# Triangular inverses on all four 64x64 tiles of the array; four embedding tiles moved into the group norm

## The edit

In `invert` every matmul carries a tile position. The half product now comes from rows 0-63 into output partitions 64-127 and from rows 64-127 into 0-63, so that it lies on the other half of the partitions than its matrix. Of the second products the one for `inv` stays on its half (rows and columns alike), the one for `inv_t` crosses back. For that, `inv`'s first level is made from a transposition on the crossed tiles as well. The half product of job j and the second products of job j-2 are interleaved block by block, and one semaphore (`made`) counts the iterations. In the layers, the projection's first four tiles and the embedding's input are loaded into `h` during the chunk loop, multiplied during the group norm, copied by ScalarE into `embedded` (in `raw`), and used from there; the norm's wait takes tiles 4 to 6, the gate projection the last.

```diff
@@ -937,49 +937,45 @@
         sb = lambda name, shape: buffer(nc, stack, name, shape)
         half = sb("half", [P, 2, blocks, CH])
         eye = M.c("ident2").unsqueeze(1).broadcast_to([P, blocks, CH])
-        with phase(nc, eyes=0, lt_ready=0, t_ready=0, half_ready=0, half_copied=0, product=0, product_used=0, dve=0) as (block, s):
-            def pairs():
-                for b in range(blocks):
-                    for rows in (slice(0, HD), slice(HD, P)):
-                        yield b, rows
-
-            def second(pe, job):
-                g = job % groups
-                pe.wait_ge(s["half_copied"], job + 1)
-                if job >= 2:
-                    pe.wait_ge(s["product_used"], job - 1)
-                for b, rows in pairs():
-                    y = half[rows, job % 2, b, :]
-                    if job < 4 * groups:
-                        nc.tensor.matmul(bank(4 + job % 2)[rows, b, :], y, inv[rows, g, b, :], start=True, stop=True)
-                    last = nc.tensor.matmul(bank(6 + job % 2)[rows, b, :], inv[rows, g, b, :], y, start=True, stop=True)
-                last.then_inc(s["product"], 1)
+        with phase(nc, eyes=0, lt_ready=0, t_ready=0, half_copied=0, made=0, product_used=0, dve=0) as (block, s):
+            halves = ((0, slice(0, HD)), (HD, slice(HD, P)))
+            here_there = (halves, halves[::-1])
 
             @block.tensor
             def _(pe):
+                def mm(out, lhs, rhs, row, col):
+                    return nc.tensor.matmul(out, lhs, rhs, start=True, stop=True, tile_position=(row, col))
 
                 for g in range(groups):
                     if g >= 2:
                         pe.wait_ge(s["t_ready"], g - 1)
-                    for b, rows in pairs():
-                        last = nc.tensor.matmul(bank(g % 2)[rows, b, :], lower[rows, g, b, :],
-                                                M.c("ident2")[rows, :], start=True, stop=True)
+                    for b in range(blocks):
+                        for row, here in halves:
+                            mm(bank(g % 2)[here, b, :], lower[here, g, b, :], M.c("ident2")[here, :], row, row)
+                        for (row, here), (col, there) in zip(*here_there):
+                            last = mm(bank(4 + g % 2)[there, b, :], M.c("ident2")[here, :], lower[here, g, b, :], row, col)
                     last.then_inc(s["lt_ready"], 1)
-                job = 0
-                for lv in range(1, 6):
-                    for g in range(groups):
-
-                        pe.wait_ge(s["t_ready"], lv * groups - groups + g + 1)
-                        if job >= 2:
-                            pe.wait_ge(s["half_copied"], job - 1)
-                        for b, rows in pairs():
-                            last = nc.tensor.matmul(bank(2 + job % 2)[rows, b, :], lower[rows, g, b, :],
-                                                    inv_t[rows, g, b, :], start=True, stop=True)
-                        last.then_inc(s["half_ready"], 1)
-                        job += 1
-                        if job >= 2:
-                            second(pe, job - 2)
-                second(pe, job - 1)
+                for job in range(5 * groups + 2):
+                    g, k, old, og = job % groups, job % 2, job - 2, (job - 2) % groups
+                    if job < 5 * groups:
+                        pe.wait_ge(s["t_ready"], job + 1)
+                    if old >= 0:
+                        pe.wait_ge(s["half_copied"], old + 1)
+                    if old == 0:
+                        pe.wait_ge(s["t_ready"], groups)
+                    if old >= 2:
+                        pe.wait_ge(s["product_used"], old - 1)
+                    for b in range(blocks):
+                        if job < 5 * groups:
+                            for (row, here), (col, there) in zip(*here_there):
+                                last = mm(bank(2 + k)[there, b, :], lower[here, g, b, :], inv_t[here, g, b, :], row, col)
+                        if 0 <= old < 4 * groups:
+                            for row, here in halves:
+                                mm(bank(4 + k)[here, b, :], half[here, k, b, :], inv[here, og, b, :], row, row)
+                        if old >= 0:
+                            for (row, here), (col, there) in zip(*here_there):
+                                last = mm(bank(6 + k)[there, b, :], inv[here, og, b, :], half[here, k, b, :], row, col)
+                    last.then_inc(s["made"], 1)
 
             @block.scalar
             def _(act):
@@ -987,9 +983,7 @@
                     nc.scalar.activation(inv[:, g], eye, ACT.Copy).then_inc(s["eyes"], 1)
                     nc.scalar.activation(inv_t[:, g], eye, ACT.Copy).then_inc(s["eyes"], 1)
                 for job in range(5 * groups):
-                    act.wait_ge(s["half_ready"], job + 1)
-                    if job >= 2:
-                        act.wait_ge(s["product"], job - 1)
+                    act.wait_ge(s["made"], job + 1)
                     nc.scalar.activation(half[:, job % 2], bank(2 + job % 2), ACT.Copy,
                                          ).then_inc(s["half_copied"], 1)
 
@@ -998,13 +992,13 @@
                 own = Own(dve, s["dve"])
                 for g in range(groups):
                     dve.wait_ge(s["eyes"], 2 * g + 2)
-                    own.mark(nc.vector.copy_predicated(view(inv[:, g]), mask(0, 0), view(lower[:, g])))
                     dve.wait_ge(s["lt_ready"], g + 1)
+                    own.mark(nc.vector.copy_predicated(view(inv[:, g]), mask(0, 0), view(bank(4 + g % 2))))
                     own.step(nc.vector.copy_predicated(view(inv_t[:, g]), mask(0, 1), view(bank(g % 2))))
                     dve.sem_inc(s["t_ready"], 1)
                 for job in range(5 * groups):
                     lv, g = 1 + job // groups, job % groups
-                    dve.wait_ge(s["product"], job + 1)
+                    dve.wait_ge(s["made"], job + 3)
                     k = job % 2
                     if lv < 5:
                         own.mark(nc.vector.copy_predicated(view(inv[:, g]), mask(lv, 0), view(bank(4 + k))))
@@ -1180,7 +1174,7 @@
 EARLY_OUT = 4
 
 
-def rwkv_branch(nc, M, x, h, y, raw, z, dg, maxima, sums, up, w_gate, w_out, col):
+def rwkv_branch(nc, M, x, h, y, raw, z, dg, maxima, sums, up, w_gate, w_out, w_proj, p_layer, embedded, col):
 
     ps = M.ps
     with ExitStack() as outer:
@@ -1188,6 +1182,8 @@
         at, bt, kt_, bonus = (sb(x, [P, RP, S]) for x in ("rw_a", "rw_b", "rw_k", "bonus"))
         end_decay = sb("end_decay", [P, RP, NCH])
         r, k, v = z[:, R_R:R_R + 3, :], z[:, R_K:R_K + 3, :], z[:, R_V:R_V + 3, :]
+        proj = h[:, 0:BEFORE // 2, :].rearrange("p u n -> p (u n)").rearrange("p (j k c) -> p j k c", j=BEFORE, k=2)
+        emb = h[:, 2:4, :]
         add = lambda j: (w_out(j)[:, RP:KT, :], lambda dve, made: nc.vector.tensor_tensor(x[:, j, :], made, x[:, j, :], ALU.add))
 
         with ExitStack() as stack:
@@ -1257,12 +1253,15 @@
                                   sbt("side_ring", [P, 3, KT - RP, P]), 3, (5, 6, 7))
             state, xs, sa = sbt("state", [P, 2, RP, HD]), sbt("xs", [P, 2, RP, CH]), sbt("sa", [P, 2, RP, CH])
             with phase(nc, zeroed=0, x_made=0, x_ready=0, sa_made=0, sa_ready=0, state_made=0, state_ready=0,
-                       y_made=0, y_ready=0, dve=0, **SideProjection.SEMAPHORES) as (block, s):
+                       y_made=0, y_ready=0, embed_landed=0, dve=0, **SideProjection.SEMAPHORES) as (block, s):
                 side.attach(s)
 
                 @block.sync
                 def _(sp):
                     side.load(sp)
+                    sp.dma_start(proj, w_proj[:, 0:BEFORE]).then_inc(s["embed_landed"], 16)
+                    sp.dma_start(emb, p_layer).then_inc(s["embed_landed"], 16)
+                    sp.wait_ge(s["embed_landed"], 32)
 
                 rows2 = (slice(0, HD), slice(HD, P))
                 part = lambda i: ps[:, i, 0:RP * CH].rearrange("p (j t) -> p j t", j=RP)
@@ -1333,18 +1332,27 @@
             sbt = lambda name, shape: buffer(nc, stack, name, shape)
             sq, rstd = sbt("sq", [P, RP, S]), sbt("rstd", [P, S])
             yr = y[:, 0:RP, :]
-            with phase(nc, mean_made=0, squared=0, var_made=0, inv_ready=0, root=0, spread=0, dve=0) as (block, s):
+            with phase(nc, mean_made=0, squared=0, var_made=0, inv_ready=0, root=0, spread=0, embed_made=0, embed_kept=0, dve=0) as (block, s):
                 @block.tensor
                 def _(pe):
                     for j in range(RP):
                         nc.tensor.matmul(ps[:, j, :], M.c("head_ones"), y[:, j, :], start=True, stop=True).then_inc(s["mean_made"], 1)
+
+                    def embed(j):
+                        for k in range(2):
+                            last = nc.tensor.matmul(ps[:, 4 + j, :], proj[:, j, k, :], emb[:, k, :], start=(k == 0), stop=(k == 1))
```

(32 more changed lines are left out.)

## The program it belongs to

```python
def rwkv7_branch(z, ...):          # per step, computed in chunks of 64 by the kernel
    sa = jnp.einsum('bhvk,bhk->bhv', state, -kk_t)
    state = (state * w_t[:, :, None, :] + sa[..., None] * (kk_t * a_t)[:, :, None, :]
             + v_t[..., None] * k_t[:, :, None, :])
    ...
    y = ((y - mean) * lax.rsqrt(var + GN_EPS)).reshape(B, S, RWKV_WIDTH) * ln_g + ln_b
    return (y + bonus) * jax.nn.silu(g)

def first_block(x, p, ...):
    for i in range(DEPTH):         # DEPTH = 2
        ...
        x = x + y @ w_out[i]
        gate = jax.nn.sigmoid(rms_norm(x, ple_norm_g[i]) @ ple_w_gate[i])
        x = x + gate * (p[i] @ ple_w_proj[i])      # p[i]: 512 x 256, ple_w_proj: 256 x 1024
    return rms_norm(x, final_norm_g)

def gated_delta_chunked(q, k, v, beta, g):         # second block, 2 directions x 8 heads x 8 chunks of 64
    L = jnp.where(strict, jnp.einsum('bhncd,bhnsd->bhncs', kb, k) * decay, 0.0)
    T = lax.linalg.triangular_solve(eye + L, eye, left_side=True, lower=True, unit_diagonal=True)
    ...
```

## Baseline

| | us |
|---|---|
| median of 3 runs | 2568.02 (2566.93 to 2571.86) |
| the profiled execution | 2569.66, span 2567.9 |
| TensorE (PE) busy | 2294.8, 89% of the span |
| weight loads (PEld) busy | 1224.1 |
| VectorE (DVE) busy | 957.9 |
| ScalarE (ACT) busy | 465.7 |
| mean granted TensorE clock | 0.942 of full speed |

### Profiler output for the unedited kernel

One profiled execution on the slowest core, in us unless ns is written; L12 is line 12 of the kernel. 1 busy time (PEld: TensorE's weight loads), 2 busy tenths in 40 slices (PEclk: granted clock), 3 DMA queues, 4 the chain that ended last, 5 costly groups with the idle time before them and its releaser, 6 DMA issues. The chain is left out here.

```text
span 2567.9 us, 44035 instructions
## 1 busy us (share of the span) xinstructions
PE 2294.8 (89%) x18641; PEld 1224.1 (48%) x18641; DVE 957.9 (37%) x1752; ACT 465.7 (18%) x916; POOL 230.3 (9%) x181
## 2 busy tenths in 40 slices
PE   7989989969898998986998977899979979999998
PEld 3543438624363343953444433598724444444442
DVE  1057785232116767523124551454320251111112
ACT  1021432010102143201122331432110110000000
POOL 0021300000011220000004530500000000000000
PEclk9999989989898999998988987999989989999999
DMA  4234010021314401002101001100032549999997
GB/s 149 68 140 164 9 45 4 23 82 33 103 52 172 139 10 37 4 23 90 60 24 66 33 25 53 47 4 20 19 107 82 231 163 403 421 422 422 422 422 301
DMA packets 60406, 327.05 MB, mean 127 GB/s; under 512 B 6976, under 2 KB 9536, under 8 KB 31168
## 3 DMA queue, kind: packets, MB, share of 16 engines
q1 hardware_dynamic: 60224, 324.45, 32.7%
HBM read 318.92 MB, written 4.72 MB: 126 GB/s over the span
## 5 line engine op out<-in xcount | busy, mean ns | idle before, releaser
L420 PE MATMUL ps<-store,side_ring 128*128 128x512 f32 x784 | 398.8, 631 | 16.4 <-DMA side_ring<-in_w_rwkv 6.6
L2381 PE MATMUL ps<-expert_ring,xe 128*64 128x512 f32 x1024 | 224.8, 597 | 2.8 <-DVE back L2490 1.7
L420 PEld LDWEIGHTS ps<-store,side_ring 128*128 128x128 f32 x784 | 136.9, 195 | 172.7 <-issue 148.7
L333 PE MATMUL ps<-store,side_ring 128*128 128x512 f32 x384 | 169.6, 605 | 1.9 <-DVE store L299 1.9
L2381 PEld LDWEIGHTS ps<-expert_ring,xe 128*64 128x64 f32 x1024 | 73.3, 138 | 150.9 <-issue 148.8
L333 PEld LDWEIGHTS ps<-store,side_ring 128*128 128x128 f32 x384 | 74.5, 195 | 95.9 <-issue 93.6
L2409 PE MATMUL ps<-expert_ring,store 128*64 128x512 f32 x512 | 113.1, 600 | 1.4 <-DVE store L2466 1.4
L1467 PE MATMUL ps<-store,weight_ring 128*128 128x512 f32 x256 | 112.0, 593 | 1.9 <-DVE store L299 1.9
L2151 PE MATMUL ps<-store,expert_ring 128*128 128x512 f32 x224 | 99.7, 608 | 10.9 <-DMA expert_ring<-in_w_merge 10.9
L420 PE MATMUL ps<-store 128*128 128x512 f32 x160 | 80.6, 658 | 19.5 <-DMA store<-in_w_merge 19.0
L2438 ACT ACTIVATE store<-ps 128x1024 f32<-128x1024 f32 x16 | 16.4, 1025 | 419.3 <-PE ps L2381 419.3
(11 more groups left out here) (421 smaller groups left out, 3842.5 us busy)
## 6 DMA issues: line engine op xcount, KB each, us to landing
expert_ring<-in_w_expert SPq DMA_DIRECT2D x192, 1024.0 KB, 16.5
mixed<-in_w_ada SPq DMA_DIRECT2D x24, 1024.0 KB, 4.8
side_ring<-in_w_attn SPq DMA_DIRECT2D x32, 512.0 KB, 3.6
side_ring<-in_w_rwkv SPq DMA_DIRECT2D x20, 512.0 KB, 4.1
weight_ring<-in_ple_gate SPq DMA_DIRECT2D x16, 512.0 KB, 4.3
side_ring<-in_w_conv SPq DMA_DIRECT2D x12, 512.0 KB, 3.4
store<-in_w_merge SPq DMA_DIRECT2D x10, 512.0 KB, 4.5
expert_ring<-in_w_merge SPq DMA_DIRECT2D x3, 1536.0 KB, 7.0
```

Source lines behind the costliest of these rows:

```text
L333: last = nc.tensor.matmul(ps[:, u, :], ring[:, u, k, :], src[:, k, :], start=(k == 0), stop=(k == kt - 1))
L420: ins = self.nc.tensor.matmul(self.ps[:, self.banks[j % banks], :], self.ring[:, j % self.slots, k, :], self.src[:, k, :], start=(k == 0), ...
L2381: last = nc.tensor.matmul(ps[w, 2 * ep + half, :], xe[:, ep, k, :], ring[:, unit % SLOTS, k2, S * half:S * half + S], start=(k == 0), stop ...
```

## Measured

The kernel needs nearly the same time, 0.41% less.

The changed kernel takes 2556.7 us (median of 8 runs, 2551.96 to 2564.7) beside 2568.12 us of the kernel before: a ratio of 0.9959, 95% interval 0.9947 to 0.9971. That is 11.4 us faster; 54 us had been forecast. The profiled execution took 2554.81 us. One run of the kernel before (8089.25 us), and in the experiments one with half the columns (2604.74 us), stand far above the rest, and the ratios leave them out.

A forecast was written before the change was run, and what follows sets the result against it. The prediction took TensorE to bound the three inverse stages. About 50 us from the straight products and 5 us from the embedding, forecast as 54 us in all, led from 2568.12 to 2514 us, range 2503 to 2562.

The forecast's parts named there:

- The pace of four tiles: Delta net inverse: with overlapping tiles at 117 ns a product, a job takes 1.87 us instead of 2.80.
- The step that failed: Three inverse stages: crossed tiles set the pace, 233 ns a block instead of 350, removing the straight products' time, 50 us.
- forecast gain of 50 us: Inverses: straight products' time removed, 30 us in the delta net and 11 us in each layer, less a little.
- Tiles that hold each other up: Inverses, slower case: a tenth more for each of 3,136 products costs 18 us, 2581 us; chance 0.08.
- The rival: Inverses: no more than one record each 29 ns issued, pace kept, only the embedding gains; 2563 us, chance 0.3.
- The embedding: Layers: four tiles moved from gate stage into group norm's reciprocal wait, 3.5 us a layer; 5 us after the deduction.
- forecast of up to 0.9: Group norm: moved embedding work ahead of the variance costs up to 0.9 us, deducted from the embedding's gain.
- the larger term: Three inverse stages: removing the straight products' time by overlapping tiles, 50 us in all.
- the smaller one: Layers: embedding's four tiles moved from the gate stage into the group norm, 5 us.

## Looking back

### Why the prediction missed the size

**The pace of four tiles was right, and did not decide.** The prediction took a tile as busy 117 ns for a product, let the crossed tiles (input and output on different partition halves) set the pace and arrived at 1.87 us a job in the delta net for 2.80. Undisturbed jobs of the changed kernel take that: the masked copies of one begin 1714.12 - 1712.25 = 1.87 us after those of the job before. The tiles do overlap; 128 records pass in 2.53 us, 20 ns each, where two tiles needed 29.

**The step that failed is that the crossed tiles, TensorE's arithmetic, would set the pace of the inverse, which was to give 50 us.** Main cause: the changed inverse is bounded by the supply of TensorE's instructions. After every 256 instructions, some 127 matmul records and their weight loads, TensorE stands idle for 0.6 to 1.3 us with "issue" as the only releaser (it waits for nothing that the profile shows), and for each such stretch the instruction queue brings one packet of 16 KB. 22 stretches took 1758.14 - 1677.74 = 80.4 us, 3.65 us each. The kernel before used up 256 instructions in 128 x 29.2 ns = 3.74 us, so it ran just below this limit and showed no stall; the whole room for a faster array was about 0.1 us in 3.74. The forecast gain of 50 us became 1.2 + 1.0 + 0.3 = 2.5 us shorter inverse stages (layer 1, layer 2, delta net) in the traces of the two kernels, and none in the medians: with the old inverse and the new embedding the kernel took 2554.94 us, with both 2556.7.

**What shows it to be the instructions.** In the delta net, counted with the semaphore instructions, exactly 256 lie between the ends of two stalls, 22 times out of 22, while a job has 96 matmul records and 96 weight loads; and each stall ends 1.2 to 1.6 us after a packet has landed. The last of the five levels makes no straight products (input and output on the same half), so a third of the instructions, and one of VectorE's two copies a job, are missing there; TensorE's idle time falls from 80.40 - 59.69 = 20.7 us in the 80.40 us ahead of it to 0.6 us in its 16.30 us (stretch, length, busy us and records of each engine, granted clock, DMA):

```profile
1677.74:1758.14 80.40, 59.69 (x2803) 56.69 (x2803) 39.77 (x60) 17.93 (x30) 0.00 (x0) 1.00 0.02 5
1758.20:1774.50 16.30, 15.74 (x535) 15.18 (x535) 6.93 (x10) 4.19 (x7) 0.00 (x0) 1.00 0.02 4
```

With the straight products left out of the whole changed kernel, and the crossed ones, the copies and the waits kept, the stalls all but vanished, the delta net's jobs took 1.87 us and the kernel 2517.08 us. A chain over the copies would have stayed in that run and would stall by the job. Tiles that hold each other up would slow the stream, but with the straight products in it 128 records pass in 2.53 us between two stalls. Products of half the columns, the same number of instructions, left the first layer's stage at 42.4 us for 42.1; as they did not shorten the time between the stalls either, that run says little of the tiles. No run changed the loading itself; that link rests on the count of 256 and on the packets.

The Trainium skill, "Runtime: NRT & Kernel Launch", instruction fetch mechanics, says that an engine's code comes in 16 KiB blocks of 256 instructions, fetched during execution over a DMA queue of the sequencer's own, and that crossing a block is mostly hidden. The trace agrees with block and count; it differs on the hiding once a block is used up in 2.5 us, when about 1.1 us a block (3.65 - 2.53) is exposed.

**The rival was named for another reason.** The prediction gave a chance of 0.3 to records being issued no faster than one each 29 ns, with 2563 us. On average that is nearly what happened, 80.40 us / 2803 = 28.7 ns, but by the block. Within a block the records came every 20 ns (128 in 2.53 us). The Trainium skill, "TensorE: Matmul & The Clock Gate", back-to-back issue gap, gives a floor of about 25 ns for up to 64 columns; four tiles at 20 ns lie below it.

**The embedding was mis-sized by a factor of two.** The prediction priced four moved tiles as eight records of 460 ns, 3.5 us a layer. A tile has two products and each product two records, so there are 16: the trace shows 8.58 us for a gate tile with an embedding and 6.87 us without, 6.9 us a layer. Against that, the group norm came out later, for a forecast of up to 0.9: in layer 2 its reciprocal began 6.06 us after its first matmul before, 7.75 us with the embedding's part alone and 9.23 us in the changed kernel. Its first six matmul records took 2.8, 4.2 and 5.5 us; the changed kernel's row:

```profile
L1339 PE MATMUL ps<-store,consts 128*128 128x512 f32 x6 | 5.5, 1083 | 2.8 <-PEq L209 2.8
```

A record of 1083 ns for 605 is TensorE at its lower clock, 1.2 GHz: the granted clock while these records ran was 0.50, after an idle stretch of 2.8 us, where the kernel before had 1.00 after 2.2 us. In layer 1 the changed kernel had 1.00 there too, and its reciprocal began after 6.35 us for 6.06. The embedding alone gave 12.3 us by the medians. In its trace the two stretches from the group norm's first matmul to the start of the gate's last VectorE instruction took 119.88 and 119.24 us for 125.06 and 124.87, 10.8 us less together. At the end of layer 2 that trace is only 8.6 us ahead of the kernel before, as the time outside these stretches grew by 2.2 us; some 3 us more appear in a later stretch at a higher granted clock (0.92 for 0.76). These 3 us also appear in the run of the kernel before with half the columns, so they aren't put down to the embedding, and how the medians' 12.3 us divide beyond the traces' 10.8 stays open.

**The forecast as a whole.** Faster was right, and 2556.7 us lies in the range of 2503 to 2562; the gain of 54 us was nearly five times the 11.4 measured, with the larger term near zero and the smaller one more than twice what was said (12.3 us by the medians for 5).

### What to carry to other kernels

Before a stream of small matmuls is made faster on the array, count its instructions: here 256, that is 64 f32 products of two records with a weight load each, were not to be had faster than one block each 3.65 us on average, 57 ns a product. If the stream is already near that, only fewer instructions help, and work moved into another stage's wait is worth more; count its records product by product. "Issue" as the releaser of a busy engine's idle time, at a period that fits a block and not the loop, is how it looks in a profile.

### What was not expected of the hardware

- Two 64x64 tiles kept 29 to 30 ns a record whether 64 or 32 columns streamed through; four tiles ran at 20 ns until the block was used up, and that did not change with 32 columns either (127 records in 2.42 to 2.63 us for 2.45 to 2.69, first layer).
- Halving the products' columns on four tiles made the kernel 0.62% slower than before: the granted clock fell to 0.50 in the delta net, and the stage took 142.5 us for 115.0.
